# Routing in two chains instead of four, and row sums made a step ahead of TensorE, in a two-layer mixture-of-experts model

### What does this kernel compute?

```python
h = x                                             # (8, 2048, 1024)
for i in range(2):
    xn = rms_norm(h, g_mix[i])
    h = h + (conformer_conv(xn, ...) if i == 0 else moba_attention(xn, ...))
    h = h + hier_moe(rms_norm(h, g_ffn[i]), ...)  # 16 experts, 1024 -> 512 -> 1024
    ple_gate = sigmoid(rms_norm(h, g_ple[i]) @ ple_w_gate[i])
    h = h + ple_gate * (p[i] @ ple_w_proj[i])

def hier_moe(xn, ...):
    g_prob = softmax(xf @ w_group + b_group)      # 4 groups, the best one is taken
    e_prob = softmax(the 4 expert logits of that group)
    e_w, e_idx = top_k(e_prob, 2); e_w = e_w / sum(e_w)
    weights = g_w * e_w                           # two experts for each token
    y = sum of weights * ((silu(xf @ w_gate[e]) * (xf @ w_up[e])) @ w_down[e])
```

### What was edited?

`back` takes a first tile and a number of tiles. It is called once for tiles 0 to 11, ahead of the mixer's last block, and once for tiles 12 to 15. Its combine weights (`wts`), the normalisation (`xnorm`) and the transposing and storing of rows (`rows`, copied from PSUM by ACT alone) become functions of their own, and the weights of the last four tiles come after the counts of the spares. The spares' lists are gathered after the token rows of the first two experts, and the register that says whether any expert overflowed is read there too. In `phase_C` the weighted sum of a tile (`prep`) is made one step ahead of its transposes (`combine`); squares go to four buffers and are made ahead of the matmuls of their column; the norm is made in two halves, in two columns.

```diff
-                def back(tt):
-                    lb = lb2[:, tt % 2]
+                def back(t0, nt):
+                    T1 = slice(t0, t0 + nt)
...
+                    lb = lb2[:, T1]
...
-                        S.copy('act' if i4 % 2 else 'dve', xrow[:, i % 3, :], pb)
+                        S.copy('act', xrow[:, i % 3, :], pb)
...
+                def load_xs():
+                    for q in range(NSP):
+                        S.dma('pool', xs[:, q:q + 1], idxd, in_idx=ov0[:, 0, q:q + 1], ins=[("idx", 0, 1, 0, 51)])
...
                 front(0)
+                xnorm(0)
                 tile_fn(2)
                 front(1)
-                back(0)
+                xnorm(1)
+                rows(0)
+                front(2)
+                rows(1)
+                xnorm(2)
+                back(0, 12)
+                wts(0, 12)
                 tile_fn(3)
...
-                front(2)
-                back(1)
+                rows(2)
                 front(3)
-                back(2)
-                back(3)
+                back(12, 4)
+                xnorm(3)
+                rows(3)
...
                 load_x(0)
                 load_x(1)
+                load_xs()
+                for e in ('pe', 'act', 'dve', 'pool', 'sp'):
+                    S.wait_tok(e, tok_nov)
+                some = nc.values_load(nov_i[0:1, 0:1], ...)
...
+                def prep(i):
+                    if i < 16:
+                        g = gb[:, i % 3]
+                        S.act(g[:, 0, :], g[:, 0, :], AF.Copy, scale=wcomb[:, 0, i:i + 1])
+                        S.stt(g[:, 0, :], g[:, 1, :], wcomb[:, 1, i:i + 1], g[:, 0, :], ALU.mult, ALU.add)
+
                 def combine(i):
...
-                    S.act(g[:, 0, :], g[:, 0, :], AF.Copy, scale=wcomb[:, 0, i:i + 1])
-                    S.stt(g[:, 0, :], g[:, 1, :], wcomb[:, 1, i:i + 1], g[:, 0, :], ALU.mult, ALU.add)
...
                     for co in range(NC8):
+                        if more and co in (0, 5, 6, 7):
+                            prep(4 * tt + {0: 7, 5: 8, 6: 9, 7: 10}[co])
+                        if late and co in (1, 2):
+                            sqs(tt - 1, co - 1)
+                        if late and co == 4:
+                            norm(tt - 1, nxt.xg, 'g_mix', 1, 1)
+                        if more and co in (3, 4):
+                            sqs(tt + 1, co - 3)
                         pg = next_ps()
...
                             elif co in (3, 4):
-                                sqs(tt + 1, RC, co - 3)
-                            elif co == 5:
-                                norm(tt + 1, xgC, 'g_ple', l)
-                            elif co > 5:
+                                ssum(RC, co - 3)
+                            elif co in (5, 6):
+                                norm(tt + 1, xgC, 'g_ple', l, co - 5)
+                            if co > 5:
                                 combine(4 * tt + 2 + co)
```

More of the change, by code:

```diff
@@ L760, in phase_B @@
                 xrow = sb(f"xrow_{l}", [128, 3, D], BF16, rc)
-                lT = sb(f"lT_{l}", [128, 2, TT], F32, rc)
+                lT = sb(f"lT_{l}", [128, 1, TT], F32, rc)
                 Mall = sb(f"Mall_{l}", [128, 16, 16], BF16, rc)
@@ L765, in T @@
                     return sb(f"{name}_{l}", shape, F32, rc)
[L767 to L799, removed]
@@ L800, in phase_B @@
-                X2 = T("r_X2", [128, 4, 16])
-                X3 = T("r_X3", [128, 4, 16])
+                NB = 12
+                lb2 = T("r_lb", [128, 16, 20])
+                R = {}
+                R["m"] = T("r_m", [128, NB])
+                R["dd"] = T("r_d", [128, NB, 4])
+                R["oh"] = T("r_oh", [128, NB, 4])
+                R["tq"] = T("r_tq", [128, NB, 4])
+                R["mq"] = T("r_mq", [128, NB])
+                R["eg"] = T("r_eg", [128, NB, 4])
+                R["se"] = T("r_se", [128, NB])
@@ new lines, in phase_B @@
+                R["gw"] = T("r_gw", [128, NB])
+                R["tmp"] = T("r_tmp", [128, NB, 4, 4])
+                R["sel"] = T("r_sel", [128, NB, 4])
+                R["m1"] = T("r_m1", [128, NB])
+                R["eq1"] = T("r_eq1", [128, NB, 4])
+                R["sel2"] = T("r_sel2", [128, NB, 4])
+                R["m2_"] = T("r_m2", [128, NB])
+                R["eq2"] = T("r_eq2", [128, NB, 4])
+                R["d21"] = T("r_d21", [128, NB])
+                R["e21"] = T("r_e21", [128, NB])
@@ new lines, in phase_B @@
+                R["den"] = T("r_den", [128, NB])
+                R["w1_"] = T("r_w1", [128, NB])
+                R["w2_"] = T("r_w2", [128, NB])
+                R["A1"] = T("r_A1", [128, NB, 4, 4])
+                R["A2"] = T("r_A2", [128, NB, 4, 4])
+                R["Q"] = R["tmp"][:].rearrange("p t g e -> p t (g e)")
+                R["X1"] = T("r_X1", [128, NB, 16])
+                R["sf"] = T("r_sf", [128, NB, 2])
+                R["se2"] = T("r_se2", [128, NB, 2])
+                R["ok2"] = T("r_ok2", [128, NB, 2])
@@ L802, in phase_B @@
+                R["ov2"] = T("r_ov2", [128, NB, 2])
+                R["s1"] = T("r_s1", [128, NB, 2])
+                R["pf"] = T("r_pf", [128, NB, 2])
+                R["ri"] = T("r_ri", [128, NB, 2])
+                R["X2"] = T("r_X2", [128, NB, 16])
+                R["X3"] = R["X1"]
+                isl = sb(f"r_isl_{l}", [128, 16, 2], I32, rc)
                 dump = T("o_dump", [128, 1])
@@ L809, in bc, with first_of, xnorm, rows @@
                 def bc(ap, n):
-                    return ap.unsqueeze(2).to_broadcast([128, 4, n])
-                def first_of(t):
-                    S.tt('dve', tq[:], t, desc.unsqueeze(1).to_broadcast([128, 4, 4]), ALU.mult)
+                    return ap.unsqueeze(2).to_broadcast([128, ap.shape[1], n])
+                def first_of(t, tq, mq, nt):
+                    S.tt('dve', tq[:], t, desc.unsqueeze(1).to_broadcast([128, nt, 4]), ALU.mult)
                     S.reduce(mq[:], tq[:], ALU.max)
                     S.tt('dve', t, tq[:], bc(mq[:], 4), ALU.is_equal)
+                def xnorm(tt):
+                    for c in range(NC8):
+                        S.stt(xnb[:, tt % 2, c, :], h[:, c, tts(tt)], P('g_ffn', l * 8 + c), rstd[:], ALU.mult, ALU.mult)
+                def rows(tt):
+                    for i4 in range(4):
+                        i = tt * 4 + i4
+                        pb = next_ps()[:].bitcast(BF16)
+                        for c in range(NC8):
+                            S.transpose(pb[:, c * 128:(c + 1) * 128], xnb[:, tt % 2, c, i4 * 128:(i4 + 1) * 128], idb[:])
+                        S.copy('act', xrow[:, i % 3, :], pb)
+                        S.dma('sp', xnd[i * 128:(i + 1) * 128, :], xrow[:, i % 3, :], outs=[("xnd", 0, 1, i, i + 1)])
                 def front(tt):
@@ L826, in front @@
                     S.act(rstd[:], rt[:], AF.Exp, scale=-0.5)
-                    S.tt('dve', lT[0:20, tt % 2, :], pT_[0:20, :], rstd[0:20, :], ALU.mult)
+                    S.tt('dve', lT[0:20, 0, :], pT_[0:20, :], rstd[0:20, :], ALU.mult)
                     pl = next_ps()
                     for i4 in range(4):
-                        S.transpose(pl[:, i4 * 20:(i4 + 1) * 20], lT[0:20, tt % 2, i4 * 128:(i4 + 1) * 128],
+                        S.transpose(pl[:, i4 * 20:(i4 + 1) * 20], lT[0:20, 0, i4 * 128:(i4 + 1) * 128],
                                     cst[0:20, CO['ident']:CO['ident'] + 20])
-                    S.tt('dve', lb2[:, tt % 2], pl[:, 0:80].rearrange("p (t n) -> p t n", n=20),
+                    S.tt('dve', lb2[:, tt * 4:tt * 4 + 4], pl[:, 0:80].rearrange("p (t n) -> p t n", n=20),
                          rb.unsqueeze(1).to_broadcast([128, 4, 20]), ALU.add)
-                    for c in range(NC8):
-                        S.stt(xnb[:, tt % 2, c, :], h[:, c, tts(tt)], P('g_ffn', l * 8 + c), rstd[:], ALU.mult, ALU.mult)
-                def back(tt):
-                    lb = lb2[:, tt % 2]
+                def back(t0, nt):
+                    T1 = slice(t0, t0 + nt)
+                    V = {k_: v_[:, 0:nt] for k_, v_ in R.items()}
+                    (m, dd, oh, tq, mq, eg, tmp, sel, m1, eq1, sel2, m2_, eq2, A1, A2, Q, X1, sf, se2, ok2, ov2, s1, pf, ri, X2) = (
+                        V[k_] for k_ in ('m', 'dd', 'oh', 'tq', 'mq', 'eg', 'tmp', 'sel', 'm1', 'eq1', 'sel2', 'm2_', 'eq2', 'A1',
+                                         'A2', 'Q', 'X1', 'sf', 'se2', 'ok2', 'ov2', 's1', 'pf', 'ri', 'X2'))
+                    lb = lb2[:, T1]
                     lg = lb[:, :, 0:4]
@@ L843, in back @@
                     S.ts('dve', oh[:], dd[:], 0.0, ALU.is_equal)
-                    first_of(oh[:])
+                    first_of(oh[:], tq, mq, nt)
                     S.act(eg[:], dd[:], AF.Exp)
-                    S.tt('dve', tmp[:], le, oh[:].unsqueeze(3).to_broadcast([128, 4, 4, 4]), ALU.mult)
```

(102 more changed lines are left out.)

### Where does the old version spend its time?

One profiled execution on the slowest core, in us unless ns is written; L12 is line 12 of the kernel. 1 busy time (PEld: TensorE's weight loads), 2 busy tenths in 40 slices (PEclk: granted clock), 3 DMA queues, 4 the chain that ended last, 5 costly groups with the idle time before them and its releaser, 6 DMA issues.

```text
span 2704.4 us, 34699 instructions; the slowest of 8 cores (2668.4 to 2704.4 us)
## 1 busy us (share of the span) xinstructions
PE 1828.9 (68%) x11056; PEld 1009.2 (37%) x11056; DVE 1001.2 (37%) x1996; ACT 825.5 (31%) x1322; POOL 467.3 (17%) x542
## 2 busy tenths in 40 slices
PE   4799076328766665365777788877973399975567
PEld 1244032114433333222245565656421255543223
DVE  3565644522221111434543333333345332323443
ACT  3334411102111111234545555555311122222322
POOL 0000401132111121331300000000011411123233
PEclk8799588659887777577899999989986599996778
DMA  6254462129999999420156777695920299998231
GB/s 175 48 161 111 121 112 46 44 63 185 197 197 188 180 172 178 157 78 16 33 69 84 100 101 102 96 109 89 165 98 16 75 281 286 292 301 240 95 115 63
DMA packets 100599, 354.15 MB, mean 131 GB/s; under 512 B 13344, under 2 KB 25632, under 8 KB 81968
## 3 DMA queue, kind: packets, MB, share of 16 engines
q0 software_dynamic: 45472, 197.78, 43.3%
q1 hardware_dynamic: 52080, 150.79, 16.6%
q10 hardware_dynamic: 2848, 3.15, 0.5%
HBM read 393.61 MB, written 137.95 MB: 197 GB/s over the span
## 4 chain that ended last, share of the span: by engine, by line
PE 47%; DMA 20%; DVE 12%; issue 8%; ACT 8%; another core or an unknown queue 3%; POOL 1%; DVEq 1%; ACTq 0%; SPq 0%; POOLq 0%
PE ps L261 42%; DMA xt<-xnd,xi 10%; DMA ysd<-ysb 5%; PE ps L265 4%; ACT sq L278 2%; DVE gb L299 2%; DMA xt<-xnd,xs 2%; DVE xgC L299 1%; DVE xnb L299 1%; DMA gpd<-gc 1%; DVE q L299 1%; ACT pt L278 1%; ACT L278 1%; ACT gb L278 1%
## 5 line engine op out<-in xcount | busy, mean ns | idle before, releaser
L261 PE MATMUL ps<-xTT,ring 128*128 128x384 bf16 (+1 forms) x2304 | 363.6, 319 | 36.1 <-DVE ysb L305 27.7
L261 PEld LDWEIGHTS ps<-xTT,ring 128*128 128x128 bf16 x2304 | 217.0, 99 | 181.9 <-issue 51.2
L261 PE MATMUL ps<-xgA,w 128*128 128x512 bf16 x768 | 192.2, 406 | 88.2 <-DMA xgA<-gpd 70.2
L265 PE MATMUL ps<-idb,xt 128*128 128x128 bf16 x800 | 72.6, 257 | 216.8 <-DMA xt<-xnd,xi 190.9
L278 ACT ACTIVATE pt<-ps,cst_s 128x512 bf16<-128x512 f32 (+1 forms) x288 | 180.4, 659 | 91.3 <-PE ps L261 84.0
L261 PE MATMUL ps<-ring,hdn 128*128 128x512 bf16 x800 | 200.1, 410 | 0.8 <-DVE hdn L281 0.8
L261 PE MATMUL ps<-xgD,wh 128*128 128x512 bf16 x512 | 139.1, 421 | 82.5 <-DVE q L299 55.0
L261 PE MATMUL ps<-sq,ones_bf 128*128 128x512 bf16 x256 | 112.1, 443 | 109.2 <-ACT sq L278 90.9
L265 PE MATMUL ps<-cst_s,gb 128*128 128x128 f32 x256 | 59.4, 409 | 168.2 <-DVE gb L299 151.9
L261 PE MATMUL ps<-xgC,ring 128*128 128x512 bf16 x512 | 164.5, 474 | 4.6 <-DVE xgC L299 3.6
L278 ACT ACTIVATE sq<-h 128x512 bf16<-128x512 f32 x192 | 113.4, 624 | 172.0 <-PE ps L261 122.2
(11 more groups left out here) (210 smaller groups left out, 2755.9 us busy)
## 6 DMA issues: line engine op xcount, KB each, us to landing
ring<-w_moe POOLq DMA_DIRECT2D x48, 1024.0 KB
ysd<-ysb SPq DMA_DIRECT2D x96, 512.0 KB
w<-w_moe POOLq DMA_DIRECT2D x48, 1024.0 KB
ring<-w SPq DMA_DIRECT2D x48, 1024.0 KB
ysd<-zt SPq DMA_DIRECT2D x19, 512.0 KB
xnd<-xrow SPq DMA_DIRECT2D x32, 256.0 KB
yT<-h SPq DMA_DIRECT2D x32, 256.0 KB
h<-xP SPq DMA_DIRECT2D x14, 512.0 KB
```

Of the source, the lines that this page charges most:

```text
L261: return self.op('pe', lambda e: e.matmul(out, lhsT=lhsT, rhs=rhs, start=start, stop=stop, **kw), ins=[lhsT, rhs], outs=[out], inc=inc)
L265: return self.op('pe', lambda e: e.transpose(out, in_, ident), ins=[in_, ident], outs=[out])
```

### How long did it take before?

| | us |
|---|---|
| median of 3 runs | 2704.12 (2691.53 to 2707.1) |
| profiled execution | 2705.48 |
| its span, slowest of 8 cores | 2704.4 |
| spans of the 8 cores | 2668.4 to 2704.4 |
| PE busy | 1828.9 (68%) |
| DVE busy | 1001.2 (37%) |
| ACT busy | 825.5 (31%) |
| POOL busy | 467.3 (17%) |
| share of the chain that ended last: PE | 47% |
| DMA | 20% |
| DVE | 12% |
| issue | 8% |
| ACT | 8% |

### What was predicted before the run?

The prediction took routing and combining in each layer to be bound by order, not by any engine's speed. Routing 80 us plus combining 75 us made 155 us, so 2704 becomes about 2550 us, between 2500 and 2615.

### Did it help?

Change in run time: -6.5%.

The kernel after takes 2530.68 us (median of 4 runs, 2520.08 to 2569.98), against 2705.61 us before. The ratio is 0.9351, with a 95% interval of 0.9297 to 0.9404: 6.5% faster, about 175 us. Ratios here leave out executions in which one die's clock was held lower; medians and ranges include them. The profiled execution took 2535.46 us, its span 2534.4 us.

The account below looks back on a forecast made before the run.

Parts of the forecast that it names:

- Combining, forecast 75 us: Combining stages: row sum made a step ahead removes about half of PE's waits, 35 us in layer 0, 40 in layer 1.
- Routing, forecast 40 us a layer: Routing's serial DVE chain: two of four 23 us passes disappear, less about 6 us for wider operations.
- The way to the other side: Row stores hold ACT; both routings grow 15 us, combine's gain lost to DVE order: about 2735 us; slower given 0.03.
- The gain lasts through the experts: Experts' weight stream, DMA engines at 1.02: starting 40 us earlier, it also ends 40 us earlier; layer 1 the same.

### Why was the prediction right, and where its parts were wrong?

The main cause of the gain is combining: with the new combining alone the kernel took 2554.32 us instead of 2693.29, ratio 0.9502 [0.9463, 0.954]. With the new routing alone it took 2683.66 us, ratio 0.9952 [0.9883, 1.002], with one die at a lower clock; the cores of the other die ended about 18 us earlier than before. The forecast of 2550 us and its range, 2500 to 2615 us, held the measured 2530.68 us. But the sum behind it was 80 us from routing and 75 from combining. By stages, the die that ended later got 27 us from routing and 147 from combining. Two errors cancelled, and that the total came so close is luck.

**Combining, forecast 75 us: the mechanism was right, the term was mis-sized; the stages gave 76 and 71 us, 147 in all.** The step said that half of PE's 152 us of waits for the row sum would go. The waits were 168 us, as one of 16.3 us for the first sum is listed under another name, and 72 us are left: 96 us went, more than half. The waits for squares, which the step had no price for, fell from 31.6 to 9.3 us. And PE's own work got shorter: the same matmuls of the two stages took 280.7 us before and 232.9 us after, on the slowest cores, while the granted clock rose from 0.74 and 0.73 to 0.80 and 0.79. Single bursts of the kernel before show the clock's two levels, 1.2 and 2.4 GHz: eight of these matmuls of 512 columns took 3.62 us at a granted clock of 0.50, just behind a wait of 9.5 us for the sum, and 1.89 us at 1.00 in a busy stretch. So a wait cost twice here, once itself and once in slow matmuls behind it. The three terms make 166 us; new waits of PE for DVE's additions to `h` (14.4 us) and longer ones for the norm (4.6 us) take 19 back, which leaves about the 147. The sum made ahead alone, with the squares and the norm as before, took the kernel to 2602.51 us, ratio 0.9666 [0.9623, 0.971], so it carries two thirds of this gain.

**Routing, forecast 40 us a layer: about right on one die, wrong on the other, and the other sets the end.** The step counted two passes of the four-tile chain, 23 us each, that disappear, less 6 us for wider operations. The 23 us held a wait of 7.9 us for PE. The chain did as said: twelve tiles took 18.8 us where four take 15.6. In both traces one die is behind the other in routing, die 0 before and die 1 after. On the die that kept pace routing fell from 190.5 to 151.3 us and from 188.8 to 156.4 us, 39 and 32 us. On the later die it fell only from 200.9 to 180.0 and from 193.2 to 186.8 us, 21 and 6 us. The step that failed is that nothing would take the place of the two passes: between the first chain and the second 54 us went by on the slowest core in layer 0, and 27 us on a core of the other die. The change puts 24 index scatters in one block of 30 us on POOL, just where ACT copies the rows of the third block, and ACT makes the squares of the last block behind those copies. One copy waited 35.4 us there in layer 1; on a core of die 0 the longest such wait was 10.4 us. Leaving the scatters out shows it (the experts then gather token 0 or stale tokens and are slower): up to the last index list the dies then differed by 1.3 and 1.2 us, where the whole change had 24 and 19, and routing on die 1 took 168.3 and 162.4 us. With the row copies moved behind the last block's logits, the scatters kept, the kernel took 2488.45 us, against 2526.49 us for the whole change on the same chip; that takes ACT's waits for row stores out of the way too, on both dies. Why one die is late and not the other is open, and what exactly ACT waited for can't be said, since the trace lacks part of that die's events. PE was held up in the same block, for 2.4 us before single transposes, so it isn't a matter of ACT's copies alone. In all eight traces the later die is the one with missing landings; whether the recording itself has a part in the delay no run tells.

The Trainium skill, on the page "DMA: Bandwidth & Descriptors", section "Queues, rings and completion order", says that a DMA's completion increment lands only after every earlier write of the same DMA engine, across its queues. The 10.4 us wait for a row store on core 0 while scatters ran says little for it: with the scatters left out the same wait was still 7.2 us. The 35.4 us on die 1 say no more for it, since the trace can't say that a store was waited for.

**The way to the other side**, that stores of rows, copied by ACT alone, would hold ACT and all squares behind them and make both routings 15 us longer: it named the right place, and for the stores a size not far off. With the scatters left out, one row copy on every core waited 7 us (layer 1) or 9 to 13 us (layer 0) for a store, and the squares stood behind it. But routing got shorter all the same, by 39 and 32 us on the die that kept pace. On the later die the price was the lost gain (21 and 6 us left of 40), and most of that came with the scatters and not with the stores.

**The gain lasts through the experts**: right. They took 473.4 us before and 473.0 us after in layer 0, with the DMA engines at 1.02 in both, and 313.3 and 311.1 us in layer 1.

### What carries over to other kernels?

Where a stage alternates short matmul bursts with waits for another engine, price the waits and then the matmuls again at the higher clock; here that was 48 us beside 118 us of waits for sums and squares. When small operations are gathered into one long chain, look at what else becomes one block with them: here 24 small DMAs in a row cost much of what the chain saved, on the die that ended last. In an in-order queue, work that nobody waits for yet (row copies) belongs behind work that the critical chain needs next (squares): one moved call gave 38 us.

### What was not expected of the hardware?

Before, the dies' medians lay 12 us apart; with the whole change die 1 was 52 us later in the profiled execution and 60 us later in another, at nearly the same granted clock (0.841 against 0.845 and 0.848). In each trace the later die was the one with about 10,000 recorded landings on a core, and the other had 11,000 to 11,800.

When the experts' token lists named mostly the same few rows, each layer's experts took 47 to 49 us longer (520.0 and 360.0 us) although they gathered as many rows. No run here shows why.
